# Two-layer hybrid kernel: attention's share of the branch stretch from 0.8 to 0.9

### What does this kernel compute?

```python
ux = hx @ w_in[l]
uc = hc @ (w_in[l] if ctx_out else w_in[l][:, OFF_K:OFF_HQ])
fx = fourier_mix(col(ux, OFF_FOURIER, FOURIER_W), w_four[l])
ax, ac = attention_group(ux, uc, base_c, q_norm[l], k_norm[l], tabs, ctx_out)
rx, rc = hgrn_group(ux, uc, base_c, lb_all[:, l], hg_norm[l], ctx_out)
x = x + g_a * (jnp.concatenate([fx, ax, rx], axis=-1) @ w_out[l])
```

### What does the change do?

The attention generator of the later layers gets positions up to 0.9 instead of 0.8, and the Fourier part, whose positions are worked out from the same constant, the last tenth. The instructions are the same; their order on PE, ACT and DVE changes, and POOL's not. The first block's branch has a share of its own and is untouched.

```diff
-        ATT_SHARE = 0.8
+        ATT_SHARE = 0.9
         GATED_SHARE = 0.8
```

### What did one profiled run look like?

The page is one execution under the profiler, slowest core; times in us unless marked ns, Lnnn a source line. Parts: engine busy times, 40 slices in busy tenths (PEclk is TensorE's granted clock), DMA queues, the critical chain, the costliest instruction groups (busy, mean ns, idle before and its releaser), DMA issues.

```text
span 2694.6 us, 38126 instructions
## 1 busy us (share of the span) xinstructions
PE 2507.0 (93%) x16690; PEld 1931.7 (72%) x16690; DVE 879.1 (33%) x1301; ACT 795.7 (30%) x1016; POOL 785.4 (29%) x262
## 2 busy tenths in 40 slices
PE   6997889999999999979899999999799978899998
PEld 5884566777777786446788888888568335788886
DVE  3003236255256432842411111112451652411113
ACT  4222233233234312523322122122422533322222
POOL 2232133343333222501222222222221422344442
PEclk9997889999999999979999999999899878999999
DMA  4431023444443101002111111111210002222221
GB/s 169 164 141 32 17 94 126 183 161 157 158 181 117 55 16 45 3 3 78 63 48 63 66 60 63 63 55 63 73 40 10 37 2 94 78 94 94 99 97 55
DMA packets 41575, 216.70 MB, mean 80 GB/s; under 512 B 4089, under 2 KB 13065, under 8 KB 18113
## 3 DMA queue, kind: packets, MB, share of 16 engines
q1 hardware_dynamic: 35624, 200.52, 20.3%
q10 hardware_dynamic: 5784, 13.74, 1.5%
HBM read 212.12 MB, written 2.13 MB: 80 GB/s over the span
## 4 chain that ended last, share of the span: by engine, by line
PE 76%; DVE 6%; ACT 3%; issue 1%; POOL 0%; DMA 0%; ACTq 0%; DVEq 0%; POOLq 0%
PE PS L661 60%; PE PS L664 3%; PE PS L1079 2%; DVE s_states L1480 2%; PE PS L1112 1%; PE PS L738 1%; PE PS L1680 1%; PE PS L1788 1%; DVE a_lo L584 1%; PE PS L1879 1%; DVE tmp L591 1%; PE PS L1129 1%; DVE x L604 1%; PE PS L1091 1%; PE PS L543 0%
## 5 line engine op out<-in xcount | busy, mean ns | idle before, releaser
L1999 POOL TENSOR_TENSOR w_lo<-raw,w_hi 128x2048 fp32r<-128x2048 f32 (+2 forms) x146 | 651.1, 4459 | 1563.1 <-ACT w_hi L774 1563.1
L661 PE MATMUL PS<-a_hi,w_hi 128*128 128x512 f32 (+1 forms) x2104 | 702.4, 376 | 58.0 <-DVE a_lo L584 30.5
L661 PE MATMUL PS<-a_lo,w_hi 128*128 128x512 f32 (+1 forms) x2104 | 688.6, 369 | 0.0
L661 PE MATMUL PS<-a_hi,w_lo 128*128 128x512 f32 (+1 forms) x2104 | 682.6, 366 | 0.0
L661 PEld LDWEIGHTS PS<-a_hi,w_hi 128*128 128x128 f32 x2104 | 364.8, 192 | 155.2 <-issue 78.3
L661 PEld LDWEIGHTS PS<-a_hi,w_lo 128*128 128x128 f32 x2104 | 366.6, 192 | 69.2
L661 PEld LDWEIGHTS PS<-a_lo,w_hi 128*128 128x128 f32 x2104 | 365.3, 192 | 62.7 <-issue 0.7
L774 ACT ACTIVATE w_hi<-raw 128x2048 fp32r<-128x2048 f32 (+2 forms) x146 | 270.4, 1852 | 342.5 <-PE PS L661 185.4
L661 PE MATMUL PS<-hid_lo,w_hi 128*128 128x512 f32 (+1 forms) x784 | 260.9, 369 | 0.0
L661 PE MATMUL PS<-hid_hi,w_hi 128*128 128x512 f32 (+1 forms) x784 | 260.5, 369 | 0.0
L661 PE MATMUL PS<-hid_hi,w_lo 128*128 128x512 f32 (+1 forms) x784 | 258.5, 366 | 0.0
(11 more groups left out here) (221 smaller groups left out, 2493.8 us busy)
## 6 DMA issues: line engine op xcount, KB each, us to landing
raw<-in_w_ada SPq DMA_DIRECT2D x48, 1024.0 KB, 6.9
raw<-in_w_ff SPq DMA_DIRECT2D x32, 1024.0 KB, 4.7
raw<-in_w_in SPq DMA_DIRECT2D x27, 1024.0 KB, 4.9
raw<-in_w_gate SPq DMA_DIRECT2D x22, 1024.0 KB, 4.8
raw<-in_w_up SPq DMA_DIRECT2D x22, 1024.0 KB, 4.8
raw<-in_w_down SPq DMA_DIRECT2D x16, 1024.0 KB, 4.8
raw<-in_w_out SPq DMA_DIRECT2D x12, 1024.0 KB, 5.6
raw<-in_w_down SPq DMA_DIRECT2D x8, 768.0 KB, 4.3
```

Source lines behind the costliest of these rows:

```text
L661: mm = p.matmul(ps[:, dst], wv[:, k, idx * P:(idx + 1) * P], av[:, k, dst], start=first, stop=last)
L1999: pool.tensor_tensor(w_lo[:, m % 2, 0:kt, 0:ncol], src, w_hi[:, m % 2, 0:kt, 0:ncol].bitcast(F32), ALU.subtract).then_inc(s_lo.sem, 1)
```

### How long did it take before?

| what | value |
|---|---|
| median of 3 runs | 2690.75 us (2690.62 to 2702.02) |
| profiled execution, own time | 2696.38 us |
| its span | 2694.6 us |
| PE busy | 2507.0 us (93%) |
| DVE busy | 879.1 us (33%) |
| ACT busy | 795.7 us (30%) |
| POOL busy | 785.4 us (29%) |
| mean granted TensorE clock | 0.948 |

### What was predicted before the run?

TensorE was taken to bound the end of both later layers' stretches, except in one hole during the last state links. About 10 us saved there and 5 us given back make -5 us: 2686 us, between 2676 and 2696.

### What happened to the run time?

Run time stayed within half a per cent, up by 0.45%.

The changed kernel takes 2705.36 us (median of 12 runs, 2702.2 to 2710.29) against 2692.03 us for the kernel before in the same session (12 runs): ratio 1.0045, 95% interval 1.0031 to 1.0059. It is slower by about 12 us. A single number hides two opposite effects, as the lengths of the two branch stretches show. Each is measured from ACT's table load at its start (L2079) to the first `a_hi` of the output product (L1725); the lengths are worked out from unrounded starts.

A forecast was written before the change was run, and what follows sets the result against it.

The forecast's parts named there:

- slower attention at the start of the stretch: Early in both later layers' branch stretches: costs nothing, and gains nothing, if VectorE and ScalarE pace the work there.
- the last hole: TensorE's wait, up to 8 us, while VectorE links the last half's states: attention's tail fills it, about 10 us saved altogether.
- the last links: VectorE's state links of the scan's last half, in both later layers: start earlier by the attention that left, 5 to 6 us.
- the 0.5% which the prediction held likely: Whole kernel: change within 0.5%, chance 0.88; faster by over 0.5%, 0.08; slower, 0.04.
- The give-back at the readout: Scan's readout: means come ahead of Fourier features, so TensorE waits 2 to 3 us per layer, 5 us in all.
- The way in which it was said to end slower: Last links not earlier, attention's tail spills past the hole, squares uncovered: 2 x 5 us more, 2700 us.

### Why was the prediction wrong?

**The outcome and its main cause.** The kernel became 0.45% slower (interval 0.31 to 0.59%), where a gain of 5 us was forecast and 2676 to 2696 us given. The cause is TensorE's clock in the first later layer. Attention spread over a longer part of the stretch put two whole attention steps instead of three into each of the first three holes, the times in which VectorE links the scan's states and PE needs other work. PE then waited 5.8 us in the first of them, where it had waited 0.5, and the granted clock fell from 1.00 to 0.50, that is from 2.4 to 1.2 GHz; the scan outputs behind the hole took 6.95 us instead of 4.16. That stretch grew from 197.8 to 226.7 us. With the share 0.9 in this layer alone the kernel took 2723.69 us, 1.02% over the kernel before; with nothing added but products in those holes whose results are thrown away it took 2702.05 us. So 21.6 of 27.9 us came back by keeping PE busy, and between the two profiles 18.7 of them lie in that stretch (229.3 and 210.6 us, at a clock of 0.75 and 0.85). The filling computes nothing that is used and makes PE do more. It hardly shortens the holes either: from the start of PE's state updates to its scan outputs the three are 33.0 us long filled and 34.1 us unfilled. So 1.1 us can come from shorter holes, and the rest goes with the clock. The Trainium skill, in "TensorE: Matmul & The Clock Gate" (section "Loop structure matters more than you think"), shows as a bad loop one with a long DMA wait between its matmuls, by which the array drops to the lower clock. This trace agrees, though its wait is for VectorE's links and not for a transfer.

**The step that failed.** The prediction put slower attention at the start of the stretch at nothing, if VectorE and ScalarE pace the work there. The condition did not hold: from 1067 to 1147 us of the trace before, PE was busy for 77.6 of 80 us at a clock of 1.00:

```profile
1067.00:1147.00 80.00, 77.60 (x1414) 35.52 (x1413) 67.43 (x104) 45.41 (x74) 45.38 (x31) 1.00 0.01 2
```

VectorE's links do end each hole, but attention in it was not free filling: it kept the clock. The prediction counted positions for the last hole only. Done for all four, with whole steps (0.057 of position for a hole, 0.0216 and then 0.0243 for a step), the count shows 3, 3, 3, 0 steps becoming 2, 2, 2, 2, so that filling one hole thins three. In place of nothing, the share 0.9 cost 27.9 us in the first layer. There the last links, which the prediction had starting 5 to 6 us earlier, start some 20 us later in the stretch (168.0 instead of 147.9 us from its start).

**What held, and what was luck.** Filling the last hole gains, as argued, and in the second layer nothing is paid for it: the steps go from 2, 2, 2, 0 to 2, 2, 2, 1, with three sums of heads besides, and behind all four holes the clock was 0.50 before the change already (in the first 4.8 us of the scan outputs of each half scan). There the last links start some 11 us earlier, PE's waits for links fell from 24.2 to 11.6 us, the stretch from 179.2 to 169.2, and with the share 0.9 in this layer alone the kernel took 2679.62 us against 2696.78, ratio 0.9942. The forecast had some 2.5 us net for it. Of the 12.6 us of waits that went, 6.1 are in the last hole, which it counted, and 6.5 in the first three, which it did not; why those three became 1.0 to 1.8 us shorter is not shown. That the ratio lies within the 0.5% which the prediction held likely is luck: a loss of 28 us in one layer and a gain of some 16 in the other nearly cancel.

**The give-back at the readout.** An idle time of 2 to 3 us was expected in each layer, because the means now come ahead of the Fourier features. The waits measured 2.4 and 2.2 us, where they had been 0.3 and 0.8. With the Fourier part alone moved, the part of the stretch behind the last scan outputs grew by 3.8 and 1.5 us, near the 5 us forecast for both, and the ratio was 1.0012 (0.9998 to 1.0027). The size was about right, and it is not what made the kernel slower.

**The way in which it was said to end slower.** That was 2700 us, if the last links do not start earlier and attention's tail spills past the last hole. In the first layer both came true: the links start later, and the tail outlasts them by 1.3 us. But the spill is small, and what delayed the links, the lower clock behind the earlier holes, was not in the account; that its time is near is chance.

**What stays open.** The filled first stretch (204.2 and 210.6 us) is still longer than with 0.8 (197.8 and 203.2). Part of that lies behind the last outputs: 1207.9 to 1257.7 us with the first layer alone at 0.9 and filled, 49.8 us, against 42.3 us before (1207.7 to 1250.0), at a clock of 0.82 against 0.89. It is 49.9 us in the changed kernel, so the filling shows no gain there; with the Fourier part alone moved it is 46.1 us, so in these profiles about half goes with that order. No run splits the rest into the moved attention and the clock. With both layers at 0.9 the same filling gained some 9 us, with the first alone 21.6; one profile puts 7.8 us of that on a longer second stretch, and why is open. Nor is it shown why the second stretch with 0.9 took 169.2, 170.2, 173.2 and 177.0 us in four profiles.

### What carries over to other kernels?

When work is interleaved by position, count in whole steps what falls into every hole of the schedule, before and after, and not only into the hole that the change is meant to fill. Filler that hides under another engine is not free to remove: look at the granted clock of the stretch behind it, since a hole that opens there is paid again by the products that follow at the lower clock. And a constant that serves two layers with different step counts should be tried in each alone: here 0.9 loses 1.02% in one and gains 0.58% in the other.

### What was unexpected of the hardware?

Work of no use made the kernel faster: 28 thrown-away products (ten of them, about 4.4 us of PE's time, in the first hole) took 21.6 us off the kernel with the share 0.9 in the first later layer alone. And the clock behind a nearly full hole is not the same in every run: two kernels with the same instructions in the first layer both waited 1.31 us for the second half scan's links, yet from those outputs to the next it was 35.2 us in one (1132.17 to 1167.40, granted clock 1.00) and 42.5 us in the other (1130.90 to 1173.41, granted clock 0.80); there, the filling of a hole to within about a microsecond does not settle the clock.
